# Another order of ScalarE's work in the second iteration of two float32 FFNs

### Which function is being tuned?

```python
def rmsnorm(x, g):
    xf = x.astype(jnp.float32)
    xf = xf * lax.rsqrt(jnp.mean(xf * xf, axis=-1, keepdims=True) + EPS)
    return xf.astype(x.dtype) * g

def swiglu(h, w_gate, w_up, w_down):
    return (jax.nn.silu(h @ w_gate) * (h @ w_up)) @ w_down
...
    h = jnp.concatenate([meta, x], axis=1)          # 16 + 512 = 528 tokens of width 1024
...
    for l in range(DEPTH):                          # DEPTH = 2
        h = h + 0.5 * swiglu(rmsnorm(h, ffn1_norm[l]), ffn1_w_gate[l], ffn1_w_up[l], ffn1_w_down[l])
        u = rmsnorm(h, mix_norm[l])
        if l < N_A:                                 # N_A = 1: pooling in layer 0, attention in layer 1
            h = h + pool_mixer(u, pool_w[l], pool_scale[l])
        else:
...
        h = h + 0.5 * swiglu(rmsnorm(h, ffn2_norm[l]), ffn2_w_gate[l], ffn2_w_up[l], ffn2_w_down[l])
...
    out = rmsnorm(h, final_norm)
    return out[:, N_META:]
```

### What was edited?

`negative` is taken out of `high`: the negated copy of a unit can now be made ahead of its high copy, and `high` makes it only where that has not been done. For the second iteration of the FFNs with 528 tokens (`part == 0 and f < 2`, iteration 1) `gating` gets a list of its own. In it the negated copies of units u + 6 and u + 7 stand one behind the other before x block 7, u + 7 being the first unit of the down projection; the SiLU of the second half comes before the negated copy of unit u + 9, the SiLU of the first half and the hidden block's high part right behind that; and the high copies of u + 9, u + 10 and u + 11 come last. The amount of work is the same on every engine.

```diff
--- before.py
+++ after.py
@@ -1147,7 +1147,18 @@
             def on_pe(name):
                 act.wait_ge(pe_done, at("pe", name))
 
-            made = [0]
+            made, negated = [0], set()
+
+            def negative(u, name=None):
+
+                if UNITS[u].raw is None or u in BY_DVE or u in negated:
+                    return
+                negated.add(u)
+                if name:
+                    on_pe(name)
+                s, r = u % RING, UNITS[u].raw
+                act.wait_ge(raw_in[r % RAW], landed(r))
+                nc.scalar.activation(wL[:, s, :], raw[:, r % RAW, :], ACT.Copy, scale=-1.0).then_inc(n_done, 1)
 
             def high(u, name=None):
 
@@ -1164,8 +1175,7 @@
                     nc.scalar.activation(wH[:, s, :], wS[:, s, :], ACT.Copy).then_inc(h_done, 1)
                     return
                 act.wait_ge(raw_in[r % RAW], landed(r))
-                if u not in BY_DVE:
-                    nc.scalar.activation(wL[:, s, :], raw[:, r % RAW, :], ACT.Copy, scale=-1.0).then_inc(n_done, 1)
+                negative(u)
                 nc.scalar.activation(wH[:, s, :], raw[:, r % RAW, :], ACT.Copy).then_inc(h_done, 1)
 
             def after(stage, j, name):
@@ -1297,6 +1307,27 @@
                        f"{st}:{it}:silu{h}")
 
                 order = turns(part, it)
+                if part == 0 and f < 2:
+                    copy(0, "x", 1, "c1")
+                    high(u + RING, f"{st}:{it}:1.1")
+                    hidden_high(f, before)
+                    copy(1, "y", 5, "c5")
+                    negative(u + 1 + RING, f"{st}:{it}:5.1")
+                    negative(u + 2 + RING, f"{st}:{it}:2.1")
+                    block47(f, 7)
+                    copy(2, "x", 6, "c6")
+                    high(u + 1 + RING, f"{st}:{it}:5.1")
+                    block47(f, 4)
+                    high(u + 2 + RING, f"{st}:{it}:2.1")
+                    high(u + 3 + RING, f"{st}:{it}:6.1")
+                    silu(1)
+                    negative(u + 4 + RING, f"{st}:{it}:3.1")
+                    silu(0)
+                    hidden_high(f, f"{st}:{it}")
+                    high(u + 4 + RING, f"{st}:{it}:3.1")
+                    high(u + 5 + RING, f"{st}:{it}:7.1")
+                    high(u + 6 + RING, f"{st}:{it}:4.1")
+                    return f"{st}:{it}"
                 ready = 0
                 for i, p in enumerate(order):
                     if p == 1:
@@ -1307,8 +1338,6 @@
                         copy(1, "y", 5, "c5", *([before + ":u221"] if reads else []))
                     elif p == 6:
                         copy(2, "x", 6, "c6", *([before + ":b"] if reads else []))
-                        if part == 0 and f < 2:
-                            block47(f, 4)
                     if p == 7:
                         silu(1)
                     elif p == 4:
@@ -1322,7 +1351,7 @@
                     if p == 1 and before:
                         hidden_high(f, before)
                     if part == 0 and p == 5:
-                        block47(f, 7 if f < 2 else 4)
+                        block47(f, 4)
                 return f"{st}:{it}"
 
             def hidden_high(f, name):
```

### Where does the old version spend its time?

One profiled execution on the slowest core, in us unless ns is written; L12 is line 12 of the kernel. 1 busy time (PEld: TensorE's weight loads), 2 busy tenths in 40 slices (PEclk: granted clock), 3 DMA queues, 4 the chain that ended last, 5 costly groups with the idle time before them and its releaser, 6 DMA issues. The chain is left out here.

```text
span 2475.9 us, 40071 instructions
## 1 busy us (share of the span) xinstructions
PE 2435.1 (98%) x16262; PEld 2223.5 (90%) x16262; DVE 1543.6 (62%) x2162; ACT 1443.3 (58%) x1901; POOL 285.9 (12%) x336
## 2 busy tenths in 40 slices
PE   7999999999999999999899999999999999999999
PEld 7999999999999999998679999977777788899998
DVE  7666656767665867565557675653676433675764
ACT  7446366564476564467565654665765465655743
POOL 0101010010011010111001101111001111011100
PEclk9999999999999999999999999999999999999999
DMA  6667594585588585688235856876446888576766
GB/s 202 158 161 174 149 229 97 140 214 132 137 203 206 130 216 149 155 206 200 69 67 141 223 127 167 220 178 157 113 113 146 192 179 190 129 190 173 187 163 154
DMA packets 245064, 404.49 MB, mean 163 GB/s; under 512 B 12385, under 2 KB 170721, under 8 KB 244881
## 3 DMA queue, kind: packets, MB, share of 16 engines
q0 software_dynamic: 47808, 174.08, 38.1%
q1 hardware_dynamic: 197072, 227.85, 28.6%
HBM read 225.73 MB, written 2.10 MB: 92 GB/s over the span
## 5 line engine op out<-in xcount | busy, mean ns | idle before, releaser
L769 PE MATMUL ps<-xbH,wH 128*128 128x256 f32 (+1 forms) x2800 | 787.2, 281 | 2.4 <-DVE m L1898 0.9
L769 PE MATMUL ps<-xbH,wL 128*128 128x256 f32 (+1 forms) x2800 | 787.1, 281 | 0.0
L769 PE MATMUL ps<-xbL,wH 128*128 128x256 f32 (+1 forms) x2800 | 787.1, 281 | 0.0
L604 POOL DMA_DIRECT2D wL<-raw x332 | 285.7, 861 | 2162.6 <-ACT wL L1168 2135.7
L769 PEld LDWEIGHTS ps<-xbH,wH 128*128 128x128 f32 x2800 | 526.0, 188 | 4.0 <-issue 3.3
L769 PEld LDWEIGHTS ps<-xbL,wH 128*128 128x128 f32 x2800 | 526.0, 188 | 0.4
L769 PEld LDWEIGHTS ps<-xbH,wL 128*128 128x128 f32 x2800 | 525.8, 188 | 0.0
L1168 ACT ACTIVATE wL<-raw 128x1024 fp32r<-128x1024 f32 x332 | 350.0, 1054 | 215.7 <-PE ps L645 176.7
L1164 ACT ACTIVATE wH<-wS 128x1024 fp32r<-128x1024 f32 x200 | 212.4, 1062 | 430.5 <-DVE wS L1651 417.5
L1169 ACT ACTIVATE wH<-raw 128x1024 fp32r<-128x1024 f32 x375 | 392.6, 1047 | 76.4 <-PE ps L645 67.8
L645 PE MATMUL ps<-aH,wH 128*128 128x264 f32 (+1 forms) x1232 | 352.8, 333 | 8.4 <-ACT wH L1169 7.1
(11 more groups left out here) (300 smaller groups left out, 3187.3 us busy)
## 6 DMA issues: line engine op xcount, KB each, us to landing
wL<-raw POOLq DMA_DIRECT2D x332, 512.0 KB, 5.7
raw<-in_ffn_w_gate SPq DMA_DIRECT2D x88, 512.0 KB, 5.1
raw<-in_ffn_w_up SPq DMA_DIRECT2D x88, 512.0 KB, 5.7
raw<-in_ffn_w_down SPq DMA_DIRECT2D x88, 512.0 KB, 5.6
raw<-in_w_in SPq DMA_DIRECT2D x56, 512.0 KB, 4.2
raw<-in_w_ffn_in SPq DMA_DIRECT2D x44, 512.0 KB, 5.6
raw<-in_w_ffn_out SPq DMA_DIRECT2D x22, 512.0 KB, 5.5
raw<-in_w_o SPq DMA_DIRECT2D x12, 512.0 KB, 5.6
```

The lines of the kernel that those rows point to most:

```text
L604: nc.gpsimd.dma_start(wL[:, u % RING, :], raw[:, UNITS[u].raw % RAW, :], accum_op=ALU.add).then_inc(lo_in[u % RING], 16)
L769: ins = nc.tensor.matmul(ps[:, 2 * s + j, 0:TH], lhs, rhs, start=p in (1, 5, 2) and k == q == 0, stop=p in (2, 3, 4) and k == KP - 1 and q ...
```

### How long did it take before?

| | |
|---|---|
| time, median of 3 runs | 2474.09 us (2463.76 to 2475.87) |
| profiled execution | 2477.68 us, span 2475.9 us |
| TensorE (PE) busy | 2435.1 us, 98% |
| VectorE (DVE) busy | 1543.6 us, 62% |
| ScalarE (ACT) busy | 1443.3 us, 58% |
| GpSimd (POOL) busy | 285.9 us, 12% |
| granted TensorE clock, mean | 0.994 |
| negated copies L1168 | 332 of 1054 ns |
| high copies L1169, L1164 | 375 of 1047 ns, 200 of 1062 ns |

### What was predicted before the run?

TensorE, busy 98% of the span, was taken to bound the kernel. Waits of 7.1 us plus 5.5 us of slow clock made 12.6 us at most; less 0.8 kept back, 11.8 us gained: 2462.3 us, range 2453 to 2471.

### Faster or slower?

Change in run time: -0.39%.

| | before | changed |
|---|---|---|
| time, median of 4 runs | 2473.82 us | 2462.50 us |
| profiled execution / span | 2477.68 / 2475.9 us | 2462.93 / 2461.1 us |
| TensorE busy | 2435.1 us | 2425.6 us |
| mean granted clock | 0.994 | 0.997 |

The ratio of the changed kernel to the kernel before is 0.9961, interval 0.9942 to 0.9980. The kernel became faster by about 11 us: by the medians 0.46%, by the ratio 0.39%.

A forecast was written before the change was run, and what follows sets the result against it.

The forecast's parts named there:

- What bounds the kernel: Whole kernel: TensorE busy 98% of the span; two waits at the 528-token FFNs' first down unit, 7.1 us together.
- What ends those waits: First down unit: DMA-added low part ends the wait; negated copy moved ahead, weights at 59.4 us, TensorE at 60.9.
- The slow clock as a second term: Behind both waits: clock at 0.50 to 0.71 loses 5.5 us; without idle time it shouldn't fall.
- The sum: Both 528-token FFNs: 7.1 us idle plus 5.5 us clock, 12.6 at most; 0.8 kept back leaves 11.8 us.
- 0.8 us kept back: Tighter order: about 0.8 us held back from the 12.6 us gain for small new waits.
- The step that missed: Second down unit: its low part should land around 65.7 us, before it is wanted at about 66.7.
- the way out that the forecast named as the strongest against itself: Before x blocks: early negations hold them up, TensorE stops inside the iteration, clock falls; about 2477 us (slower: 0.04).

### Why was the prediction right?

The forecast was 2462.3 us with a range of 2453 to 2471 us; 2462.5 us was measured, against 2473.8 us before. It gave 0.47 to faster by over 0.5% and 0.49 to within 0.5%; the medians differ by 0.46%, the ratio says 0.39%, near that bound. That the time came within 0.2 us of the forecast is partly luck, as the interval of the ratio spans gains of 5 to 14 us; what bears the account out is the gain measured place by place.

**What bounds the kernel.** It said that TensorE, busy 98% of the span, leaves only its few waits to be won, and that two of them, 3.8 and 3.3 us, stand in front of the first down projection of the two 528-token FFNs. Both went; 0.7 us of wait is left at a place where there was none.

**What ends those waits.** It read them against the profile, which named ScalarE's high copy, as waits for the low part that a DMA adds onto the negated copy. That is the main cause of the gain: the low part of the first down unit came too late, and it now comes in time. Before, that DMA was issued at 57.45 us and landed 7.1 us later, at 64.55, and TensorE started at 64.69. In the changed kernel it is issued at 51.32 us and lands at 58.0, and TensorE starts at 59.92 without a wait. From the end of the negated copy to the landing it took 7.0 us, where the forecast had carried over 7.5. With that negated copy alone moved ahead of x block 7, both waits vanished and 9.6 of the 11.4 us were gained between the second iteration of the first FFN and the end of the second FFN's first down projection. With all of the new order but this copy, TensorE waited 3.4 and 3.9 us again, and the kernel took 2470.5 us against 2458.2 us of the changed one on the same chip.

**The slow clock as a second term.** It added 5.5 us for matmuls at 1.2 instead of 2.4 GHz behind the two waits, on the ground that the clock falls only because TensorE stands idle. With idle stretches of 3.8 and 4.4 us put into the changed kernel at the same place for another reason, the granted clock fell to 0.50 again and cost 5.0 us beside the idle time, while DMAs and copies stayed where they were. In the changed kernel the clock was 1.00 with the DMA share at 1.07. The section "Part 1: The HAM clock gate" of the Trainium skill's page "TensorE: Matmul & The Clock Gate" describes a gate that grants half the clock to an idle array and the full clock to a busy one; the trace agrees, with 0.50 behind the idle time and 1.00 without it.

**The sum.** Idle 7.1 us and clock 5.5 us, 0.8 us kept back, made 11.8 us. From the second iteration of the first FFN to the end of the second FFN's first down projection the kernel gained 11.49 us. Idle time fell by 3.1 us in the first FFN (0.7 us of the new wait already taken off) and by 3.3 us in the second, which leaves 2.2 + 2.9 = 5.1 us for the clock. That is 6.4 us of idle time for a forecast of 7.1 less 0.8, and 5.1 us for one of 5.5: each term is within 0.5 us.

**The step that missed.** It expected the second down unit's low part about 1 us before it was wanted, taking 7.5 us from the end of its negated copy as for the first unit. It took 66.66 - 57.31 = 9.35 us: the DMA needed 9.0 us from issue to landing, where the same unit's had needed 7.7 us in the kernel before, and TensorE waited 0.69 us. Why it needed more is not shown; the DMA share was about 1.07 in both kernels. The 0.8 us kept back for small new waits happened to cover that.

**The other parts of the order.** The earlier SiLUs and the earlier high part of the hidden block, and the other copies' places, are worth little: with the negated copy moved alone, the kernel was 1.8 us slower over the same part than with the whole change. In the first FFN 0.7 us of that is the way out that the forecast named as the strongest against itself: the copies put ahead of x block 7 held it up, and TensorE stopped for it inside the iteration for 1.0 us, of which a later wait took back 0.4; the clock stayed at 1.00. The changed kernel has no such wait, since it makes one high copy behind the block instead of ahead of it. In the second FFN 0.5 of 1.1 us is a wait for the hidden block's low part; for the other 0.6 us the trace names no wait. The forecast had set no price on these parts.

**What stays open.** When both kernels were measured again, the kernel before stood 8.5 us above the changed one by the medians, not 11.3 us; the ratios are 0.9961 and 0.9970, and each lies in the interval of the other (0.9955 to 0.9986 and 0.9942 to 0.9980). Single executions of the kernel before reached from 2459.9 to 2481.4 us. Whether the clock falls behind these waits in every execution of it was not seen, since one execution of it was profiled; in the three profiles that have such waits, six of them, it fell behind each.

### What carries over to other kernels?

Where a wait is put down to a copy that ended long ago, look for the DMA that hangs on an earlier copy, and add its issue time and its own time to landing: if the sum meets the start of the waiting instruction, it is the likely cause, and moving that one copy alone tests it. On an engine with a fixed list, put the instruction that starts a slow transfer ahead of those whose result is used in place; the move costs little where the work behind it has slack, but look at what it holds up: here x block 7 came late enough for a wait of 1.0 us until a high copy was moved behind it. Price an idle stretch of TensorE of 3 to 4 us by the windows behind it as well: here 7.1 us of waits carried another 5 us of slow clock.

### What did the runs show of the hardware?

Sums of 512 KB by DMA, all alike, took 4.6, 6.7 and 9.0 us from issue to landing in the changed kernel, issued at 50.4, 51.3 and 57.6 us beside other transfers (DMA share 0.87 between 49 and 53 us, about 1.07 between 60 and 68 us); a time to landing taken from one place doesn't hold 7 us later. And idle time of 0.7 to 1.0 us in these two FFNs (at 57 and 66.7 us and, with the single move, at 53.9 and 67.5 us) left the granted clock at 1.00, while 3.3 to 4.4 us were followed by 0.50 in each of the six places that have it. Short waits were not free of a lower clock everywhere: in the kernel before, between 1180 and 1240 us, with eight waits of 0.5 to 1.4 us, the mean was 0.94; in the changed kernel, with six of 0.7 to 0.8 us, it was 0.97, and in the kernel with the idle time put back, with nine of 0.5 to 1.4 us, 1.00. What lowered it there is not shown.
